# Two-layer hybrid encoder on 8 cores: per-unit attention output buffers, two merge-load buffers, other places for gate weights and router transposes, shorter copy rows

### Which function is being tuned?

```python
for l in range(2):
    h = h + hybrid_mixer(rmsnorm(h, norm_mix_g[l]), ...)
    h = h + hierarchical_moe(rmsnorm(h, norm_ffn_g[l]), ...)
return rmsnorm(h, norm_final_g)

# hybrid_mixer
q, k, v, u, gates = split(xn @ w_in)
# 3 head groups x 4 heads of 64, band of 128 keys at dilation 1, 4, 16, shared bias;
# the three groups' outputs are merged per position by softmax denominators
y_attn = dilated_attention_mixture(q, k, v, rel_bias) @ w_proj_attn
y_pool = multiscale_pool(u, pool_w, pool_scale) @ w_proj_pool
g = sigmoid(gates).reshape(B, S, 2, D)
y = (g[:, :, 0] * y_attn + g[:, :, 1] * y_pool) @ w_out

# hierarchical_moe: top-1 of 8 groups, then top-2 of its 8 experts
h = silu(xb @ w_gate_e[e]) * (xb @ w_up_e[e]) @ w_down_e[e]
```

### What was edited?

Six things are changed.

- `stg` has 32 buffers, one per unit of the first two head groups, instead of 3 used in turn. VectorE no longer waits for stores; ScalarE waits once for all of them before it first writes `mixedT`, which now overlaps `stg`. In layer 1 VectorE waits for the stores of `hB` before the attention.
- `mgL` has two buffers instead of one, each with its own semaphores; the merge loads wait for the last query and key projection step.
- During attention `wga0` and `wpa` are loaded ahead; `wpp` is loaded after the last pooling projection step. `wga1` now joins `wga2` and `wga3` at the start of the gate phase, ahead of `wr`.
- The router's transposes and logits of a tile run two gate steps (one tile) later, so the gate loop has 43 steps and not 41.
- A weight copy is issued as rows of 1024 elements (4 KB read) instead of 4096 (16 KB read).
- Tiles are placed at other addresses.

```diff
-    stg = [at("stg%d" % i, [128, OW], F32, A0 + 92672 + 1056 * i) for i in range(3)]
+    stg = [at("stg%d" % i, [128, OW], F32, A0 + 105056 + 1056 * i) for i in range(32)]
-    mgL = at("mgL", [128, 4, 2, OW], F32, A0 + 129632)
+    mgL = [at("mgL%d" % i, [128, 4, 2, OW], F32, A0 + (129632, 16128)[i]) for i in range(2)]
...
-        return (n - 10) // 2 if n >= 10 and n % 2 == 0 else None
+        return (n - 12) // 2 if n >= 12 and n % 2 == 0 else None
...
-        for n in range(41):
+        for n in range(43):
...
         elif what == "m":
+            if st == ("m", UORDER[0], 0):
+                for gi in range(2):
+                    stores_done(e, l, gi)
...
-            return stg[unit_store(gi, i) % 3][:, 0:256]
+            return stg[gi * 16 + i][:, 0:256]
...
-    def stores_done(e, l, k):
+    def stores_done(e, l, gi):
-        e.wait_ge(sem("st%d" % (k % 3)), 16 * (l * len(range(k % 3, 32, 3)) + k // 3 + 1))
+        e.wait_ge(sem("st%d" % gi), 16 * 16 * (l + 1))
...
-        if gi < 2 and unit_store(gi, i) >= 3:
-            stores_done(e, l, unit_store(gi, i) - 3)
...
         e.wait_ge(sem("biasN"), 16)
+        if l == 1:
+            for k in range(4):
+                e.wait_ge(sem("hb%d" % k), 16 * 4)
...
-        e.dma_start(out=wc_d[i], in_=weight_rows(l, CASTX[i // 3], i % 3)).then_inc(sem("wc%d" % (i % 3)), 16)
+        pieces = lambda ap: ap.rearrange("p (k n) -> (p k) n", n=1024)
+        e.dma_start(out=pieces(wc_d[i]), in_=pieces(weight_rows(l, CASTX[i // 3], i % 3))).then_inc(sem("wc%d" % (i % 3)), 16)
...
         steps_done(e, l, ("qk", 2, 15))
-        for j in range(2):
-            pool_wga(e, l, j)
-        e.dma_start(out=wpp[:], in_=w_pp_d[l].rearrange("(g p) n -> p g n", p=128)).then_inc(sem("wpp"), 16)
+        pool_wga(e, l, 0)
+        for half in range(2):
+            e.dma_start(out=wpa[64 * half:64 * half + 64, :, :],
+                        in_=w_pa_d[l][128 * half:128 * half + 128, :].rearrange("(c p) n -> p c n", p=64)).then_inc(sem("wpa"), 16)
...
         steps_done(e, l, ("u", UORDER[3], 3))
-        for half in range(2):
-            e.dma_start(out=wpa[64 * half:64 * half + 64, :, :],
-                        in_=w_pa_d[l][128 * half:128 * half + 128, :].rearrange("(c p) n -> p c n", p=64)).then_inc(sem("wpa"), 16)
+        e.dma_start(out=wpp[:], in_=w_pp_d[l].rearrange("(g p) n -> p g n", p=128)).then_inc(sem("wpp"), 16)
...
     def pool_gate(e, l):
+        for j in range(1, 4):
+            pool_wga(e, l, j)
         e.dma_start(out=wr[:], in_=wr_d[l].rearrange("(c p) n -> p c n", p=128)).then_inc(sem("wr"), 16)
-        for j in range(2, 4):
-            pool_wga(e, l, j)
...
-        for k in range(29, 32):
-            stores_done(e, l, k)
+        for gi in range(2):
+            stores_done(e, l, gi)
...
+        steps_done(e, l, ("qk", 2, 15))
         for tb in range(4):
-            if tb > 0:
-                e.wait_ge(sem("merged"), (l * 4 + tb) * 2)
+            if tb >= 2:
+                e.wait_ge(sem("merged"), (l * 4 + tb - 1) * 2)
             for g in range(2):
-                e.dma_start(out=mgL[:, :, g, :], in_=og_d[g, tb * 512:(tb + 1) * 512, :].rearrange("(t p) c -> p t c", p=128)).then_inc(sem("mg%d" % g), 16)
+                e.dma_start(out=mgL[tb % 2][:, :, g, :],
+                            in_=og_d[g, tb * 512:(tb + 1) * 512, :].rearrange("(t p) c -> p t c", p=128)).then_inc(sem("mg%d_%d" % (tb % 2, g)), 16)
```

More of the change, by code:

```diff
@@ L210, in build @@
     oT = at("oT", [128, 2, S_], BF16, A0 + 121440)
-    mgL = at("mgL", [128, 4, 2, OW], F32, A0 + 129632)
[L212 to L216, removed]
+    mgL = [at("mgL%d" % i, [128, 4, 2, OW], F32, A0 + (129632, 16128)[i]) for i in range(2)]
+    og1 = [at("og1_%d" % i, [128, 4, 256], F32, A0 + 138880 + 4096 * i) for i in range(2)]
+    om = at("om", [128, 4, 256], BF16, A0 + 147072)
+    tmpm = [at("tmpm%d" % i, [128, 2, 256], F32, A0 + 149120 + 2048 * i) for i in range(2)]
+    pq = [at("pq%d" % i, [128, 512], BF16, A0 + (92672 if i < 3 else 153216 - 3072) + 1024 * i) for i in range(6)]
+    M0 = A0 + 156288
     nM = at("nM", [128, 4, 4], F32, M0)
@@ L227, in build @@
     T = [at("T%d" % i, [128, 544], F32, A0 + 41216 + 2176 * i) for i in range(4)]
[L229 to L237, removed]
+    wga = [at("wga%d" % i, [128, 8, 2, 256], BF16, A0 + (0, 16640, 41216, 49408)[i]) for i in range(4)]
+    wpp = at("wpp", [128, 4, D], BF16, A0 + 95840)
+    wo = at("wo", [128, 8, D], BF16, A0 + 24832)
+    yT = [at("yT%d" % i, [128, 8, 512], BF16, A0 + 57600 + 8192 * i) for i in range(2)]
+    hh = [at("hh%d" % i, [128, D], F32, A0 + 73984 + 4096 * i) for i in range(4)]
+    junkG = [at("junkG%d" % i, [128, D], BF16, A0 + 90368 + 2048 * i) for i in range(2)]
+    wpa = at("wpa", [128, 2, D], BF16, A0 + 8192)
+    wr = at("wr_s", [128, 8, 72], F32, A0 + 12288)
+    g0 = at("g0", [128, 512], F32, A0 + 14592)
     g1 = at("g1", [128, 512], F32, A0 + 129632)
@@ L871, in unit_sums @@
         if gi < 2:
-            return stg[unit_store(gi, i) % 3][:, 256:264]
+            return stg[gi * 16 + i][:, 256:264]
         return sums1[:, i, :]
-    def unit_store(gi, i):
-        return gi * 16 + i
-    def stores_done(e, l, k):
-        e.wait_ge(sem("st%d" % (k % 3)), 16 * (l * len(range(k % 3, 32, 3)) + k // 3 + 1))
+    def stores_done(e, l, gi):
+        e.wait_ge(sem("st%d" % gi), 16 * 16 * (l + 1))
     def dve_bias(e, l, gi, i):
@@ L905, in dve_out @@
             e.wait_ge(sem("merged"), (l * 4 + i // 4 - 2) * 2 + 2)
-        if gi < 2 and unit_store(gi, i) >= 3:
-            stores_done(e, l, unit_store(gi, i) - 3)
         e.tensor_copy(out=unit_row(gi, i), in_=B[5][:, 0:256]).then_inc(sem("oe"), 1)
     def dve_merge(e, l, tb, part):
-        o1 = og1[tb % 2]
+        o1, mg = og1[tb % 2], mgL[tb % 2]
         den1, neg1 = sums1[:, 4 * tb:4 * tb + 4, 0:4], sums1[:, 4 * tb:4 * tb + 4, 4:8]
@@ L915, in dve_merge @@
         if part == 0:
-            e.wait_ge(sem("mg0"), 16 * (M + 1))
-            e.wait_ge(sem("mg1"), 16 * (M + 1))
+            for g in range(2):
+                e.wait_ge(sem("mg%d_%d" % (tb % 2, g)), 16 * (l * 2 + tb // 2 + 1))
             e.wait_ge(sem("oe"), (l * 3 + 2) * 16 + 4 * tb + 4)
-            step(e.tensor_tensor(out=nM[:], in0=mgL[:, :, 0, 260:264], in1=mgL[:, :, 1, 260:264], op=ALU.min))
+            step(e.tensor_tensor(out=nM[:], in0=mg[:, :, 0, 260:264], in1=mg[:, :, 1, 260:264], op=ALU.min))
             after_step(e)
@@ L923, in dve_merge @@
             step(e.tensor_tensor(out=dtm[:, :, 0:2, :], in0=nM[:].unsqueeze(2).to_broadcast([128, 4, 2, 4]),
-                                 in1=mgL[:, :, :, 260:264], op=ALU.subtract))
+                                 in1=mg[:, :, :, 260:264], op=ALU.subtract))
             e.tensor_tensor(out=dtm[:, :, 2, :], in0=nM[:], in1=neg1, op=ALU.subtract).then_inc(sem("mg_d"), 1)
@@ L927, in dve_merge @@
             e.wait_ge(sem("mg_e"), M + 1)
-            step(e.tensor_tensor(out=ptm[:, :, 0:2, :], in0=etm[:, :, 0:2, :], in1=mgL[:, :, :, 256:260], op=ALU.mult))
+            step(e.tensor_tensor(out=ptm[:, :, 0:2, :], in0=etm[:, :, 0:2, :], in1=mg[:, :, :, 256:260], op=ALU.mult))
             step(e.tensor_tensor(out=ptm[:, :, 2, :], in0=etm[:, :, 2, :], in1=den1, op=ALU.mult))
@@ L945, in dve_merge @@
             wide = lambda g: wtm[:, ts, g, :].unsqueeze(3).to_broadcast([128, 2, 4, 64])
-            step(e.tensor_tensor(out=heads(tmpm[0][:]), in0=heads(mgL[:, ts, 0, 0:256]), in1=wide(0), op=ALU.mult))
-            step(e.tensor_tensor(out=heads(tmpm[1][:]), in0=heads(mgL[:, ts, 1, 0:256]), in1=wide(1), op=ALU.mult))
+            step(e.tensor_tensor(out=heads(tmpm[0][:]), in0=heads(mg[:, ts, 0, 0:256]), in1=wide(0), op=ALU.mult))
+            step(e.tensor_tensor(out=heads(tmpm[1][:]), in0=heads(mg[:, ts, 1, 0:256]), in1=wide(1), op=ALU.mult))
             after_step(e)
@@ L1458, in sp_mixer @@
                 dil, sub, blk = unit_of(gi, i)[0:3]
-                k = unit_store(gi, i)
                 e.wait_ge(sem("oe"), (l * 3 + gi) * 16 + i + 1)
-                e.dma_start(out=og_d[gi, tok_slice(dil, sub, 128 * blk, 128), :], in_=stg[k % 3][:]).then_inc(sem("st%d" % (k % 3)), 16)
-        for k in range(29, 32):
-            stores_done(e, l, k)
+                e.dma_start(out=og_d[gi, tok_slice(dil, sub, 128 * blk, 128), :], in_=stg[gi * 16 + i][:]).then_inc(sem("st%d" % gi), 16)
+        for gi in range(2):
+            stores_done(e, l, gi)
+        steps_done(e, l, ("qk", 2, 15))
         for tb in range(4):
-            if tb > 0:
-                e.wait_ge(sem("merged"), (l * 4 + tb) * 2)
+            if tb >= 2:
+                e.wait_ge(sem("merged"), (l * 4 + tb - 1) * 2)
             for g in range(2):
-                e.dma_start(out=mgL[:, :, g, :], in_=og_d[g, tb * 512:(tb + 1) * 512, :].rearrange("(t p) c -> p t c", p=128)).then_inc(sem("mg%d" % g), 16)
+                e.dma_start(out=mgL[tb % 2][:, :, g, :],
```

(1 more changed line is left out.)

### Where does the old version spend its time?

The page is one execution under the profiler, slowest core; times in us unless marked ns, Lnnn a source line. Parts: engine busy times, 40 slices in busy tenths (PEclk is TensorE's granted clock), DMA queues, the critical chain, the costliest instruction groups (busy, mean ns, idle before and its releaser), DMA issues.

```text
span 4317.6 us, 61238 instructions; the slowest of 8 cores (4251.7 to 4317.6 us)
## 1 busy us (share of the span) xinstructions
PE 2582.1 (60%) x22168; PEld 1831.8 (42%) x22168; DVE 1164.5 (27%) x2092; ACT 1079.8 (25%) x2091; POOL 1044.3 (24%) x1233
## 2 busy tenths in 40 slices
PE   5267498535565566666234675985355656666663
PEld 3134244334455455555113342443245555555551
DVE  3147543251111111111121476432511111111114
ACT  4136333101111211112121363331011211111122
POOL 0002200023333433333100022000233333333330
PEclk9678699768787877888577886997577878788885
DMA  9945578889999999996878344788899999999966
GB/s 182 116 59 83 97 118 153 154 155 201 194 196 197 192 204 188 201 184 134 163 181 91 66 85 97 122 152 150 150 200 193 197 192 195 199 191 202 187 137 242
DMA packets 208547, 690.94 MB, mean 160 GB/s; under 512 B 63260, under 2 KB 116540, under 8 KB 156032
## 3 DMA queue, kind: packets, MB, share of 16 engines
q0 software_dynamic: 159632, 566.07, 75.9%
q1 hardware_dynamic: 48624, 120.95, 8.6%
HBM read 1473.40 MB, written 201.06 MB: 388 GB/s over the span
## 4 chain that ended last, share of the span: by engine, by line
DMA 48%; PE 30%; DVE 7%; issue 6%; ACT 3%; another core or an unknown queue 2%; POOLq 1%; POOL 1%; SPq 1%; DVEq 0%; ACTq 0%
DMA y_scr<-ye,yix 20%; DMA wov<-w_gate_e,wix 11%; PE ps_B L635 10%; DMA og_scr<-stg 4%; PE ps_B L612 4%; DMA hh<-hB_scr 3%; PE ps_Bx L385 3%; DMA hB_scr<-hx 3%; PE ps_B L515 3%; DMA hh<-x 3%; PE ps_Bx L393 2%; ACT xeT L794 2%; DMA yt<-y_scr 2%; DMA mgL<-og_scr 2%
## 5 line engine op out<-in xcount | busy, mean ns | idle before, releaser
L635 PE MATMUL ps_B<-xeT,ws 128*128 128x128 bf16 x8192 | 578.0, 240 | 401.4 <-ACT xeT L794 377.5
L635 PEld LDWEIGHTS ps_B<-xeT,ws 128*128 128x128 bf16 x8192 | 557.1, 122 | 419.3 <-issue 419.0
L635 PE MATMUL ps_B<-xeT,wov 128*128 128x128 bf16 x3968 | 349.3, 274 | 414.5 <-DMA wov<-w_gate_e,wix 408.3
L1204 DVE TENSOR_TENSOR hw<-sil,ps_B 128x512 bf16<-128x512 f32 x190 | 130.6, 688 | 1537.7 <-PE ps_B L635 1425.4
L635 PEld LDWEIGHTS ps_B<-xeT,wov 128*128 128x128 bf16 x3968 | 341.3, 135 | 421.4 <-issue 421.4
L798 ACT ACTIVATE sil<-ps_B 128x512 f32<-128x512 f32 x190 | 114.1, 601 | 1008.0 <-PE ps_B L635 897.1
L804 ACT ACTIVATE ye<-ps_B,cws 128x512 bf16<-128x512 f32 x190 | 130.7, 688 | 657.8 <-DMA y_scr<-ye,yix 364.0
L612 PE MATMUL ps_B<-ws,hw 128*128 128x512 bf16 x1024 | 246.2, 382 | 11.6 <-issue 10.5
L794 ACT COPY xeT<-ps_Bx 128x1024 bf16<-128x1024 bf16 x190 | 191.9, 1010 | 240.7 <-PE ps_Bx L625 240.4
L1193 DVE TENSOR_SCALAR ye<-ps_B,cws 128x512 bf16<-128x512 f32 x190 | 142.7, 751 | 400.0 <-DMA y_scr<-ye,yix 263.4
L515 PE MATMUL ps_B<-xnT,wga 128*128 128x512 bf16 x1024 | 240.2, 389 | 3.5 <-ACTq L337 3.5
(11 more groups left out here) (195 smaller groups left out, 3713.8 us busy)
## 6 DMA issues: line engine op xcount, KB each, us to landing
ws<-w_gate_e POOLq DMA_DIRECT2D x96, 1024.0 KB
ws<-w_up_e POOLq DMA_DIRECT2D x96, 1024.0 KB
ws<-w_down_e POOLq DMA_DIRECT2D x96, 1024.0 KB
ws<-wc_scr POOLq DMA_DIRECT2D x96, 1024.0 KB
wc_scr<-w_gate_e POOLq DMA_DIRECT2D x32, 1024.0 KB, 16.5
wc_scr<-w_up_e POOLq DMA_DIRECT2D x32, 1024.0 KB, 14.3
wc_scr<-w_down_e POOLq DMA_DIRECT2D x32, 1024.0 KB, 19.2
hA_scr<-hh SPq DMA_DIRECT2D x32, 512.0 KB, 7.3
```

Source lines behind the costliest of these rows:

```text
L635: t = e.matmul(out=bank(n)[:, fc * 128:(fc + 1) * 128], lhsT=w[:, c, fc, :], rhs=xeT[k][:, c, :], start=(c == 0), stop=(c == 7))
L1204: e.tensor_tensor(out=hw[k][:], in0=sil[k][:], in1=bank(up_bank(i) + 1)[:], op=ALU.mult).then_inc(sem("hw"), 1)
```

### What were the times without the change?

| | |
|---|---|
| median of 3 runs | 4315.73 us (4315.19 to 4320.43) |
| the profiled execution | 4318.7 us, its span on the slowest core 4317.6 us |
| spans of the cores | 4251.7 to 4317.6 us |
| TensorE matmul | 2582.1 us busy, 60% |
| VectorE, ScalarE, GpSimd | 1164.5, 1079.8, 1044.3 us busy |
| moved by DMA | 690.94 MB, mean 160 GB/s |
| chain that ended last | DMA 48%, TensorE 30%, VectorE 7%, issue 6%, ScalarE 3% |

### What did the forecast say?

Before the experts the kernel was taken to wait for transfers. The gains and losses, 105 + 85 + 45 + 90 - 20 + 10 = 315 us, led to a forecast of 4,000 us, range 3,890 to 4,120.

### Did it help?

The edit saved 4.2% of the run time.

The changed kernel took 4138.59 us (median of 4 runs, 4110.39 to 4163.04), against 4318.08 us for the kernel before in the same comparison. The ratio is 0.9578, 95% interval 0.9537 to 0.9619: 4.2% or about 182 us faster. The prediction had 4,000 us and 3,890 to 4,120.

A forecast was written before the change was run, and what follows sets the result against it.

The forecast's parts named there:

- The waits for stores, counted as 105 + 85 us: First two head groups: a buffer per unit ends waits for stores of attention results, 105 us in layer 0, 85 in layer 1.
- The gate stages, counted as 90 us of gain: Gate stages: smaller copy pieces let residual loads through and later router transposes hide waits, 45 us a layer, 90 together.
- The prediction's way to a slower kernel: Shorter pieces make each of 96 copies cost some 7 us more, 670 us, ending near 4,340 us; chance of slower 0.03.
- The gate weights moved into the gate stage, counted as 20 us of loss: Gate stages: gate weights now loaded there cost about 10 us a layer, 20 us in the sum.
- The router's transposes, moved a tile later: Gate stages: the later router transposes hide about 1 us a tile, within the 45 us counted a layer.
- The merge buffers, counted as 45 us of gain: Merge stage: two merge buffers remove most of the merge-load waits (44 us and 24 us), counted as 45 us together.
- Layer 1's first tiles, counted as 10 us of gain: Layer 1's first tiles get about 10 us back.

### Why was the prediction right about the direction and the attention, and wrong about the size?

The forecast was 315 us of gain, the measured one is 182 us. The main cause of the gain is the buffer per unit of the first two head groups. With it alone the kernel took 4170.3 us, by the ratios 153 of the 182 us; with all the rest of the change but three buffers it took 4280.72 us, 0.4% below the kernel before, with an interval that includes none. Together the two runs show that the waits for these stores are the cause. Of the 133 us that the forecast had too much, the gate stages make up 93 (70 us of gain forecast with the gate weights counted in, 22.9 us of loss measured) and the third group 32. What the merge buffers, the weights' places, the router's later transposes and the addresses are worth one by one was not measured.

**The waits for stores, counted as 105 + 85 us: right in cause and sum, in part by luck.** The two stages shrank by 116.5 and 88.2 us. The 32 units (128 queries x 4 heads each) of a layer's two groups were forecast at about 130 us, at the pace of a window of 103 us in which TensorE was busy 99.6 us, and take 151 and 145 us at the median core. That window holds 780 of the 1,106 matmuls of the two windows before the third group, which by its own pace makes 146 us for all: the 130 us were too few. The count of 105 us still held because it left room for GpSimd, busy with its copies, to be late for the pooling. GpSimd was not late: on all cores it waited, 0.8 to 23.8 us, for the last query and key projection. The slower units used that room.

**The gate stages, counted as 90 us of gain: this is the step that failed.** The prediction said that smaller copy pieces let the loads of the residual rows through (SyncE issues one for each tile), past the large weight copies. It failed twice. First, the pieces are not smaller: in both kernels each copy ends in 32 packets of 32,768 bytes, and with the copies issued again as rows of 4096 elements the ratio was 0.9584 against 0.9578. The Trainium skill, in "DMA: Bandwidth & Descriptors", section "Why a DMA increments its semaphore by 16 and not by 1", says that one descriptor moves one contiguous run of the last dimension. The trace agrees for the pattern that the instruction carries: it has 32 runs of 32,768 bytes in both kernels, since the rows of 1024 elements lie in contiguous memory and were joined before it. Second, shorter packets would not have helped: with the copies really in packets of 8,192 bytes, by a padded destination, the gate stages took 388.5 and 393.0 us, and on the four cores with the higher clock (0.80) a residual load landed in 18 to 22 us at the median, as without them. The prediction's way to a slower kernel, some 7 us more for each copy in shorter pieces, didn't show either: the kernel with the 8,192-byte packets was level (0.9562), and by the DMA share of core 0's gate stage in layer 0 (0.90 instead of 0.86 of 384 us) its 24 copies took an estimated 0.6 us more each.

What holds the stage is the 24 copies in it, whatever the size of their packets. With them taken out, it fell to 314.2 and 316.4 us and the loads landed in 3.6 to 4.9 us. The loads are on SyncE's queue and the copies on GpSimd's. The Trainium skill says, in the same page's "Rules for kernel authors", that spreading transfers over issuing engines brings no bandwidth, since all run on the same 16 DMA engines; the trace agrees, as SyncE's loads land in 18 to 21 us beside GpSimd's copies and in 3.6 to 4.9 us without them. The changed kernel shows the same in another way: in layer 0's gate stage, cores 2 and 3 had a granted clock of 0.74 and TensorE busy 312 us, the others 0.82 or 0.83 and 269 to 278 us. Their stages were hardly longer, 399 and 397 against 384 to 398 us; their chains waited 59 and 57 us for residual loads, those of the others 126 to 161 us. Most of what a faster TensorE gains there it waits. The prediction had seen the DMA share of 0.86 and counted 45 us a layer all the same; none of it came. Whether the copies hold the stage by the sum of the transfers, or by making each load late with only four buffers for them, was not separated: the engines are busy 330 of 384 us, so the sum alone doesn't fill the stage.

**The gate weights moved into the gate stage, counted as 20 us of loss: about right.** In the changed kernel the chain has a wait of 13 to 18 us for these weights (`wga`) at the start of each gate stage of every core, in the kernel before at one of the sixteen. The two stages grew by 22.9 us, and by 13 us in the kernel with three staging buffers and all the rest of the change; stages that no edit touched differ by up to 14 us between executions, so the chain's wait is the better evidence. The router's transposes, moved a tile later, were not tried alone, so what they hide is not known.

**The merge buffers, counted as 45 us of gain: too large.** The third group, where the merge is, gave 13.1 us over both layers in the changed kernel and 29 us (14 + 15) in the one with three staging buffers. The waits between merge loads did go: the chain of the slowest core before had 14.43, 7.10 and 22.27 us of merge loads in layer 0's third group, the chain below has only the first. But a new wait stands ahead of it. The chain of core 1 of the changed kernel (columns: start, length, what):

```profile
263.46 1.21 SPq L1461
264.77 0.77 SPq L1461
266.34 19.68 DMA og_scr<-stg
286.56 12.56 DMA mgL<-og_scr
301.08 3.57 PE ps_Bx L399 x8
```

The last stores land 20 us after their issue and the first merge load takes 12.56 us more, as the attention now ends while the stores and copies are still under way: the DMA share of this core is 1.03 from 250 to 270 us and 0.91 from 270 to 290 us. The four cores on which this wait is long need 159 to 162 us for the third group, the others 134 to 137 us.

**Layer 1's first tiles, counted as 10 us of gain: not seen.** The prediction gave no reason for it, and the stretch from the experts to the next attention became 4.8 us shorter, too little to be told from none.

### What carries over to other kernels?

A wait for a buffer is worth its whole length only if what follows has room. Take the buffer's waits from a window in which the engine is idle, and the pace without them from a window in which it isn't, counted by its share of the operations; here that gives 146 us for a stage that took 151 and 145 us. For waits on a small transfer behind large ones, in a stage as full as this one (DMA share 0.83 to 0.86), count nothing until some of the large ones are taken out, and look where they go: here the stage gave 151 us and the experts took back 143 us. Look at the packet sizes in the trace before counting on a new access pattern: a rearranged view of contiguous memory may be the same transfer.

### What did the runs show of the hardware that was not expected?

- A copy from DRAM to DRAM with a cast takes 4.11 us for a packet of 32,768 bytes (8.0 GB/s per engine), a weight load to on-chip memory 0.69 us for one of 8,192 bytes (11.8 GB/s), both means on the slowest core of the kernel before. One copy of 1 MB, 32 packets over 16 engines, costs 8.2 us of all engines, and 24 of them 197 us; the DMA busy time in the gate stage of core 0 fell from 0.86 x 384 = 330 us to 0.40 x 318 = 127 us without them.
- A queue can hold up its issuing engine: the issue of a store of 132 KB, 0.32 us as a rule, took up to 45.5 us in the changed kernel and 3.1 us at most before.
- In the gate stage of layer 0, cores 2 and 3 ran at a granted clock of 0.74 in one execution, with TensorE busy some 40 us longer than on the others, and ended it only some 10 us later than the median of those (389 us), as the stage waits for transfers.
- TensorE did the 1,056 matmuls of the first two head groups in 152 us at a granted clock of 0.75, when it waited for stores in between, and in 138 us at 0.97 without these waits (core 0, layer 0).
- A DRAM-to-DRAM copy of contiguous memory had the same 32 pieces of 32,768 bytes whether issued as rows of 1024 or of 4096 elements; 64 elements of padding behind each row of the destination made them 128 pieces of 8,192 bytes.
